# Moving operands 16 bytes further, dense products in parts of 256 columns

## The edit

Small unused tensors are put ahead of the activations (16 bytes per partition), ahead of the squares (192 bytes) and ahead of the arena (32 bytes), and 84 bytes ahead of the spectrum within the arena, so that the four have the same address modulo 256. The weights stay where they are. In `tile`, each of the three matmuls of a feature-major block is issued in parts of 256 columns: two parts for a full tile, one for a half. Each part names the same weights. The first part of the first block of a tile has the start flag, the last part of the last block the stop flag. The token-major tiles (`T["rows"]`) and the Fourier and retention products keep their widths.

```diff
+        sb("ahead_of_acts", [P, 4])
         with nc.sbuf_tensor("arena2", [P, 2 * KT * S], F32) as arena2:
             pass
         acts = {"A2": sb("act2", [P, 2, KT, S], F32R), "A1": sb("act1", [P, 2, KT, S], F32R)}
...
         tmp = sb("tmp", [P, 2, S])
+        sb("ahead_of_squares", [P, 48])
         with nc.sbuf_tensor("squares_r", [P, TC, 256], F32R) as squares_r:
...
         exponent = sb("exponent", [P, 8])
+        sb("ahead_of_arena", [P, 8])
         with nc.sbuf_tensor("arena_r", [P, ARENA], F32R) as arena_r:
...
         NYQUIST_AT = free_at[0]
-        take(EVEN)
+        take(EVEN + 21)
...
                 cols = slice(0, n) if half is None else half_cols(half)
+                parts = [slice(c, min(c + W2, cols.stop)) for c in range(cols.start, cols.stop, W2)]
...
                         wh, wl = w_hi[:, s, col:col + P], w_lo[:, s, col:col + P]
-                        xh, xl = src[:, 0, k, cols], src[:, 1, k, cols]
-                        o = dst[:, cols]
-                        nc.tensor.matmul(o, wh, xh, start=first, stop=False)
-                        nc.tensor.matmul(o, wh, xl, start=False, stop=False)
+                        xh, xl = src[:, 0, k], src[:, 1, k]
+                        for part in parts:
+                            nc.tensor.matmul(dst[:, part], wh, xh[:, part], start=first and part == parts[0], stop=False)
+                        for part in parts:
+                            nc.tensor.matmul(dst[:, part], wh, xl[:, part], start=False, stop=False)
                         if inside:
                             inside()
-                        mm = nc.tensor.matmul(o, wl, xh, start=False, stop=last)
+                        for part in parts:
+                            mm = nc.tensor.matmul(dst[:, part], wl, xh[:, part], start=False, stop=last and part == parts[-1])
```

## The computation

```python
proj = (n @ w_in[l]).astype(f32)
...
h = h + (merged @ w_out[l].astype(f32)).astype(h.dtype)
...
u = rmsnorm(h, norm_ffn_g[l]) @ ffn_w1[l]
h = h + (jnp.square(jax.nn.relu(u)) @ ffn_w2[l]).astype(h.dtype)
...
y_f = fourier_mix(u_f) @ w_fourier
y_r = retention_branch(q, k, v, g) @ w_ret
...
u = h @ w_up
...
return (jax.nn.gelu(a, approximate=False) * b) @ w_down
```

## Baseline

| | |
|---|---|
| time, median of 3 runs | 2,905.43 us (2,904.99 to 2,905.44) |
| span of the profiled execution | 2,902.9 us |
| TensorE busy, matmuls | 2,885.3 us, 99%, 19,658 matmuls |
| TensorE busy, weight loads | 2,415.3 us, 83%, 19,658 loads |
| VectorE, ScalarE, GpSimd busy | 1,570.4, 1,109.4, 1,585.3 us |
| chain that ended last | TensorE 98%; lines 906, 907 and 910 25% each |
| mean granted TensorE clock | 0.999 of 2.4 GHz |

### Its profile

The page is one execution under the profiler, slowest core; times in us unless marked ns, Lnnn a source line. Parts: engine busy times, 40 slices in busy tenths (PEclk is TensorE's granted clock), DMA queues, the critical chain, the costliest instruction groups (busy, mean ns, idle before and its releaser), DMA issues.

```text
span 2902.9 us, 49417 instructions
## 1 busy us (share of the span) xinstructions
PE 2885.3 (99%) x19658; PEld 2415.3 (83%) x19658; DVE 1570.4 (54%) x2227; ACT 1109.4 (38%) x1689; POOL 1585.3 (55%) x1912
## 2 busy tenths in 40 slices
PE   9999999999999999999999999999999999999998
PEld 7877777788888888888888898888898888988887
DVE  5467888424556666775434274435763441473635
ACT  4454445333443332443433243333433342342323
POOL 6432233355546666577544556565584444565654
PEclk9999999999999999999999999999999999999999
DMA  4211111233326687433222223232333222232232
GB/s 173 95 46 42 43 55 54 98 138 102 125 85 226 234 280 261 165 124 123 86 87 72 94 88 111 90 106 87 111 126 109 79 89 84 88 102 95 95 102 73
DMA packets 92292, 322.21 MB, mean 111 GB/s; under 512 B 10144, under 2 KB 14368, under 8 KB 91808
## 3 DMA queue, kind: packets, MB, share of 16 engines
q1 hardware_dynamic: 84544, 302.39, 31.6%
q10 hardware_dynamic: 7520, 16.67, 1.7%
HBM read 315.09 MB, written 3.93 MB: 110 GB/s over the span
## 4 chain that ended last, share of the span: by engine, by line
PE 98%; issue 1%; POOL 1%; DVE 1%; DMA 0%; ACT 0%; POOLq 0%; SPq 0%; ACTq 0%; DVEq 0%
PE bank L906 25%; PE bank L910 25%; PE bank L907 25%; PE bank L1254 2%; PE bank L899 2%; PE bank L901 2%; PE bank L900 2%; PE bank L1265 2%; PE bank L1273 1%; PE bank L934 1%; PE bank L936 1%; PE bank L935 1%; PE bank L958 1%; PE bank L960 1%; PE bank L1786 1%
## 5 line engine op out<-in xcount | busy, mean ns | idle before, releaser
L837 POOL TENSOR_TENSOR w_lo<-w_raw,w_hi 128x256 fp32r<-128x256 f32 x1736 | 1420.4, 853 | 984.7 <-ACT w_hi L1863 974.0
L906 PE MATMUL bank<-act,w_hi 128*128 128x512 f32 (+1 forms) x3464 | 1312.1, 379 | 4.2 <-POOL w_lo L837 1.9
L910 PE MATMUL bank<-act,w_lo 128*128 128x512 f32 (+1 forms) x3464 | 1292.0, 373 | 0.0
L907 PE MATMUL bank<-act,w_hi 128*128 128x512 f32 (+1 forms) x3464 | 1290.9, 373 | 0.0
L906 PEld LDWEIGHTS bank<-act,w_hi 128*128 128x128 f32 x3464 | 652.4, 188 | 127.0 <-issue 8.9
L910 PEld LDWEIGHTS bank<-act,w_lo 128*128 128x128 f32 x3464 | 652.2, 188 | 115.5
L907 PEld LDWEIGHTS bank<-act,w_hi 128*128 128x128 f32 x3464 | 652.9, 188 | 106.2
L1863 ACT CAST w_hi<-w_raw 128x1024 fp32r<-128x1024 f32 (+1 forms) x438 | 454.1, 1043 | 338.0 <-DMA w_raw<-in_weights 156.2
L1871 ACT ACTIVATE arena<-bank 128x512 f32<-128x512 f32 (+1 forms) x177 | 104.1, 592 | 416.9 <-PE bank L910 400.3
L855 POOL TENSOR_TENSOR stats<-stats,exponent 128x8 f32<-128x8 f32 (+2 forms) x38 | 46.6, 1226 | 296.6 <-DVE stats L2918 150.2
L2604 DVE TENSOR_TENSOR act<-tmp,act 128x512 fp32r<-128x512 f32 (+1 forms) x140 | 122.2, 873 | 77.2 <-ACT act L1890 72.7
(11 more groups left out here) (362 smaller groups left out, 3067.7 us busy)
## 6 DMA issues: line engine op xcount, KB each, us to landing
w_raw<-in_weights SPq DMA_DIRECT2D x471, 512.0 KB, 3.5
arena<-in_ada SPq DMA_DIRECT2D x96, 512.0 KB, 4.7
arena<-in_strips ACTq DMA_DIRECT2D x8, 448.0 KB, 3.6
arena<-in_x ACTq DMA_DIRECT2D x1, 2048.0 KB, 11.0
y_scratch<-tmp ACTq DMA_DIRECT2D x7, 256.0 KB, 2.0
arena<-y_scratch ACTq DMA_DIRECT2D x1, 1792.0 KB, 7.9
arena<-in_dft ACTq DMA_DIRECT2D x2, 777.5 KB, 4.3
arena<-in_x SPq DMA_DIRECT2D x3, 512.0 KB, 7.3
```

Source lines behind the costliest of these rows:

```text
L837: ins = nc.gpsimd.tensor_tensor(w_lo[:, k, cols], weights_of(u)[:, cols], w_hi[:, k, cols].bitcast(F32), ALU.subtract)
L906: nc.tensor.matmul(o, wh, xh, start=first, stop=False)
L907: nc.tensor.matmul(o, wh, xl, start=False, stop=False)
L910: mm = nc.tensor.matmul(o, wl, xh, start=False, stop=last)
```

## Expected

TensorE, busy for 99%, was taken to set the time through the distance between products. Savings of 76 us and 18 us, together 94 us off 2,905, gave 2,812 us; range 2,765 to 3,020 us, 0.56 for faster.

## Timing with the edit

New time over old: 1.0178, so slower.

The changed kernel takes 2,957.44 us (2,956.78 to 2,958.22) beside 2,905.27 us before: a ratio of 1.0178, 95% interval 1.0163 to 1.0192, or 52 us slower. The forecast was 2,812 us, faster.

What follows compares the result with a forecast made beforehand.

Steps and rivals of the forecast that it cites:

- What bounds the kernel: TensorE, busy for 99% of the span: the distance from one product to the next counts, 226.7 ns at 512 columns.
- The cost of the split: Dense products cut in two: if the 13 ns is fixed per product, 8,760 x 13.3 ns = +117 us.
- What the addresses give back: Dense products at the new offset: a part takes 109 ns, saving 76 us and 18 us, together 94 us.
- the point of no gain: Dense products: the time of a 256-column part at which the split breaks even, 113.4 ns in the prediction.
- a collision of the two operands' reads: Dense products: the loss depends on where the operands lie; wholly removed, it would save 117 us and 22 us more.
- The other side named beside it: Dense products: the loss belongs to each product, twice as many lose it, about 3,015 us; chance of slower 0.41.
- its two ends: Whole kernel: 2,812 us if most of the loss goes, about 3,015 us if each product keeps it; little between.

## Afterwards

### Why the prediction was wrong

The kernel became 52 us slower because two parts of 256 columns take 233.3 ns together, where the one product of 512 columns that they replace took 226.7 ns.

**What bounds the kernel: right.** The forecast took the time of a product to be the time from its start to the next one's start, with TensorE busy for 99% and nothing else waited for. It stayed so: 99% after, and the 52 us come out of these times alone. Before, a product of 512 columns took 226.7 ns and one of 256 took 120 ns; after the change a part of 256 took 116.7 ns. 8,760 products x 6.6 ns = 58 us more, 1,632 half-tile products x 3.3 ns = 5 us less: 53 us, where 52 us were measured.

**The cost of the split: right.** The forecast read from the kernel before that a product takes about 13 ns more than its columns do at 2.4 GHz, at either width, and priced the split at +117 us if nothing else changed. With the split alone, every tensor at its old address, the kernel took 3,013 us, +108 us, at 120.0 ns for a part. Of these 108 us the new addresses gave back only 56 (2,957 us).

**What the addresses give back: wrong, and this step turned the sign.** Here a distance is the start address of the activations minus that of the weights, modulo 256 bytes: 0 before and 32 after. The forecast took it that the new distance removes most of the 13 ns, so that a part takes 109 ns and the kernel 2,812 us (its terms add up to 2,811); a part of 113.3 ns was the point of no gain. A part took 116.7 ns: 3.3 ns less, not 11. With the parts kept and a distance of 16 bytes, the kernel took 2,999 us, with parts of 117.5 to 120 ns; with 128 bytes 2,996 us, with 118.8 ns. At none of the distances tried (0, 16, 32, 128 bytes) did a part come under 116.7 ns on the mean of a stretch that was read (24 to 66 products). The ground for the step was thin, and could be seen so: the one row that spoke for it were the products on the spectrum in the Fourier stage, at 117.3 ns beside the 120 ns of the half tiles. They differ in more than the address (their widths are 256 and 258 columns in turn), and at most they showed that an address can be worth 2.7 ns, about the size that was then found; nothing showed that it can be worth 11.

The Trainium skill, page "TensorE: Matmul & The Clock Gate", section "Back-to-back issue gap", puts the isolated gap of a matmul at 2.4 GHz at the time of its columns plus 2.5 ns, which is an estimate of 109 ns for 256 columns and 216 ns for 512. For a stream of weight loads and matmuls in pairs the same section says that both set the spacing, and gives about 131 ns at 512 columns. The traces here, streams of fp32r products that each load weights, agree with neither figure: 116.7 to 120 ns at 256 columns and 226.7 to 234 ns at 512 in the stretches read.

**What was not in the sum: the addresses cost the wide products time.** The forecast thought of the new addresses only as a gain. With the addresses of the change and the old width of 512 columns the kernel took 2,954 us, +49 us: a product of 512 columns went from 226.7 to 234 ns, while the half tiles of 256 columns went from 120 to 116.7 ns. The change as built has no product of 512 columns left in its feature-major tiles, so this is not where its 52 us come from; but it decides what the split costs there. Both halves of the change are slower alone. They do not add (108 and 49 us alone, 52 us together): at the shifted addresses two parts cost as much as one whole product, 233.3 and 234 ns, and the split then costs only 3.5 us.

**What the addresses act through: half shown.** The forecast spoke of a collision of the two operands' reads. That the distance between the operands gave the parts their 3.3 ns was shown: with the weights moved by the same 32 bytes as the activations, the parts were back at 120.0 ns and the kernel at 3,014 us. Whether reads collide was not shown. What makes a narrow product shorter and a wide one longer at 32 bytes stays open, and so does whether the loss belongs to the product or to its weight load: in every run each product has a weight load of its own (19,658 before, 28,466 after), so none separates the two.

**The other side named beside it was nearer.** The forecast put the strongest slower case at 3,015 us, every product losing its 13 ns. The parts alone did that (3,013 us). The forecast saw little between its two ends, 2,812 and 3,015 us; the built change lies just there, since the addresses take a quarter of the loss off a part and not all or nothing. That its wide range holds 2,957 us is owed to its two ends, not to a cause that it had foreseen.

**The offset itself.** The padding of 16 bytes in the source took 32 bytes in memory. It did not decide the outcome: with a distance of 16 bytes in fact the kernel was slower still, by 41 us.

### What to carry to other kernels

When products follow each other without a wait, read the distance between starts at both widths before cutting them: the columns' time is the same, and what each product loses beside it is paid once more for each cut, at the addresses as they are. A hoped-for gain from addresses is priced at the difference that rows already show between two addresses, not at the whole loss that it might remove. And look up the addresses in the built program: a small tensor meant as padding may be rounded up.

### What the runs showed of the hardware

- The distance between weights and moving operand modulo 256 changes a product's time, and not in the same way for each width: for 0, 32 and 128 bytes a product of 256 columns took 120, 116.7 and 118.8 ns, one of 512 columns 226.7, 234 and 232.5 ns. Of these three, 0 was the best for 512 columns and the worst for 256.
- It is the distance and not the address of the moving operand alone: moving both by 32 bytes gave 120.0 ns again. The distance is not all: at 32 bytes the products on the spectrum, of 256 and 258 columns in turn, took 118.7 ns.
- At each distance tried (0, 16, 32 and 128 bytes) a dense product of 256 columns in fp32r took 10 to 13 ns more than the 106.7 ns of its columns at 2.4 GHz (granted clock 0.999), and each of the 28,466 products of the changed kernel had its own weight load, also where the one ahead had loaded the same weights.
